# Tile 1's half of the second convolution columns placed behind tile 0's first expert queries

**Trace summary.** How to read it: one execution, slowest core, us unless ns; L and a number is a source line. 1 busy time by engine, 2 the same in 40 slices (tenths; PEclk the granted TensorE clock), 3 DMA queues, 4 the chain that set the end, 5 groups by cost and what they waited for, 6 DMA issues and landing times.

```text
span 1880.7 us, 18965 instructions
## 1 busy us (share of the span) xinstructions
PE 1629.8 (87%) x6220; PEld 953.4 (51%) x6220; DVE 1051.8 (56%) x2696; ACT 555.5 (30%) x1672; POOL 639.2 (34%) x532
## 2 busy tenths in 40 slices
PE   9999999998788888887887779897888898877776
PEld 7888886985334444444443236653444444422232
DVE  4112202224777766676776654766577667677664
ACT  1111000101333433333333333433233433333432
POOL 1000000001554543444555430243444444454552
PEclk9999999999999999999999999998999999999999
DMA  9444233565999999999999996899999999999997
GB/s 253 126 122 167 97 135 134 182 251 211 420 422 421 421 421 417 416 417 417 412 417 405 422 360 225 323 389 367 407 421 421 421 422 420 422 419 422 404 422 294
DMA packets 153071, 642.55 MB, mean 342 GB/s; under 512 B 9987, under 2 KB 50067, under 8 KB 87180
## 3 DMA queue, kind: packets, MB, share of 16 engines
q0 software_dynamic: 74976, 540.92, 69.8%
q1 hardware_dynamic: 77996, 100.42, 16.1%
HBM read 640.19 MB, written 1.11 MB: 341 GB/s over the span
## 4 chain that ended last, share of the span: by engine, by line
PE 41%; DMA 35%; DVE 8%; issue 7%; ACT 5%; POOL 3%; SPq 1%; DVEq 0%; POOLq 0%; ACTq 0%
DMA arena<-in_peer_uv,arena 33%; PE ps L1206 14%; PE ps L862 9%; DVE arena L1665 5%; PE ps L885 4%; PE ps L850 3%; PE ps L1083 3%; POOL arena L568 3%; PE ps L910 2%; PE ps L839 2%; DMA wbuf<-in_peer_w_q 1%; ACT arena L720 1%; PE ps L1140 1%; ACT arena L715 1%; DMA wbuf<-in_w_in 1%
## 5 line engine op out<-in xcount | busy, mean ns | idle before, releaser
L1206 PE MATMUL ps<-arena 128*128 128x512 f32 x2048 | 959.8, 613 | 215.3 <-ACT arena L720 214.2
L568 POOL DMA_INDIRECT arena<-in_peer_uv,arena x512 | 627.9, 1226 | 1030.8 <-PE ps L1206 571.0
L1665 DVE CUSTOM_DVE_ANT_0 arena<-xn,arena 128x1024 f32<-128x1024 f32 x512 | 622.1, 1224 | 373.2 <-DMA arena<-in_peer_uv,arena 362.2
L1206 PEld LDWEIGHTS ps<-arena 128*128 128x128 f32 x2048 | 377.3, 193 | 743.4 <-issue 386.7
L710 ACT ACTIVATE arena<-arena 128x2 f32<-128x2 f32 x252 | 51.3, 204 | 808.0 <-DVE arena L1665 807.9
L720 ACT ACTIVATE arena<-const,arena 128x128 f32<-128x128 f32 x504 | 174.7, 393 | 8.2
L862 PE MATMUL ps<-hT,wbuf 128*128 128x256 f32 x704 | 153.0, 379 | 1.1 <-DMA wbuf<-in_w_in 1.1
L862 PEld LDWEIGHTS ps<-hT,wbuf 128*128 128x128 f32 x704 | 133.4, 190 | 19.7 <-issue 1.5
L715 ACT ACTIVATE arena<-arena 128x1 f32<-128x1 f32 x504 | 121.3, 288 | 8.2
L1083 PEld LDWEIGHTS ps<-hT,wbuf 128*128 128x128 f32 x736 | 89.8, 195 | 30.3 <-issue 17.8
L1083 PE MATMUL ps<-hT,wbuf 128*128 128x128 f32 x736 | 90.5, 278 | 11.5 <-DMA wbuf<-in_peer_w_q 10.6
(11 more groups left out here) (196 smaller groups left out, 1157.0 us busy)
## 6 DMA issues: line engine op xcount, KB each, us to landing
wbuf<-in_w_in SPq DMA_DIRECT2D x36, 512.0 KB, 6.6
wbuf<-in_w_in SPq DMA_DIRECT2D x7, 2048.0 KB, 8.3
wbuf<-in_conv_w_in SPq DMA_DIRECT2D x6, 2048.0 KB, 7.9
wbuf<-in_peer_w_q SPq DMA_DIRECT2D x6, 2048.0 KB, 10.8
arena<-in_peer_uv,arena POOLq DMA_INDIRECT x512, 12.3
wbuf<-in_attn_w_qkv SPq DMA_DIRECT2D x3, 2048.0 KB, 28.3
arena<-in_attn_w_o SPq DMA_DIRECT2D x3, 2048.0 KB, 13.6
wbuf<-in_w_out SPq DMA_DIRECT2D x2, 2048.0 KB, 10.8
```

The lines of the kernel that those rows point to most:

```text
L568: pool.indirect_dma_start(ring[:, e % RING], None, A["peer_uv"], bass.IndirectOffsetOnAxis(ap=expert[:, unit % 2, e:e + 1], axis=0))\
L1206: last = mm(ps[t][:, s * 512:(s + 1) * 512], diag[:, e % RING], ring[:, e % RING, D + s * 512:D + (s + 1) * 512], start=False, stop=False, ...
L1665: last = nc.vector.tensor_tensor_reduce(out=ring[:, e % RING, 0:D], in0=xn[:, v // PEER_HEADS], in1=ring[:, e % RING, 0:D], scale=1.0, sca ...
```

**Old kernel.**

| what | before |
|---|---|
| median of three executions | 1880.18 us |
| profiled execution, and its span | 1882.52 us, 1880.7 us |
| busy: TensorE, VectorE, ScalarE, GpSimd | 1629.8, 1051.8, 555.5, 639.2 us |
| bytes moved, mean rate | 642.55 MB, 342 GB/s |
| chain that ended last: TensorE, transfers, VectorE, issue | 41%, 35%, 8%, 7% |

**Task.**

```python
def _short_conv_mixer(x, w_in, w_conv, w_out):
    gate_b, gate_c, h = jnp.split(x @ w_in, 3, axis=-1)
    y = lax.conv_general_dilated(gate_c * h, w_conv[:, None, :].astype(h.dtype), window_strides=(1,),
        padding=((CONV_WIDTH // 2, CONV_WIDTH // 2),), dimension_numbers=("NWC", "WIO", "NWC"),
        feature_group_count=D_MODEL)
    return (gate_b * y) @ w_out

def _peer(xn, w_q, subkeys, u_tab, v_tab):
    ...
    q = (t @ w_q).reshape(n_tok, PEER_HEADS, 2, SUB_DIM)
    sc = jnp.einsum("thpd,hpnd->thpn", q, subkeys).astype(jnp.float32)
    sv, si = lax.top_k(sc, PEER_TOPK)
    ...
    top_v, pos = lax.top_k(cand, PEER_TOPK)
    idx = jnp.take_along_axis(cidx, pos, axis=-1)
    g = jax.nn.softmax(top_v, axis=-1)
    ...
        u = jnp.take(u_tab, ic, axis=0)
        h = jnp.einsum("cd,ced->ce", xc, u)
        a = gc.astype(xc.dtype) * jax.nn.gelu(h, approximate=False)
        return jnp.einsum("ce,ced->cd", a, jnp.take(v_tab, ic, axis=0))
```

**Patch.** The second half of the columns of the three groups is computed for tile 0 alone (`near`; 129 tokens where the taps need a neighbour), and its other tokens (`late`) behind tile 0's first queries. These three weights have a place of their own (`late_w`), which is also the place of ring tiles 2 to 7. The output products of tile 1 move into slots 6 to 16 of the first expert layer, a quarter of a half at a time. Query part 2 of that layer moves into its loop as well. The fills of the three buffers are renumbered, and two slot tables, which both expert layers use, change.

```diff
@@ -76,21 +76,22 @@
-FILLS = ([0] + [3] * 3 + [1] * 9, [3] * 4 + [1] * 11, [3] * 4 + [1] + [2] * 2 + [1] * 6)
-QUERY_FILLS = (((0, 10), (1, 11), (2, 10)), ((0, 12), (2, 12), (1, 14)))
-FREED_BY = {(0, 10): ("queries", 6), (1, 11): ("queries", 7), (2, 10): ("queries", 8),
-            (0, 11): ("q2", 3), (2, 11): ("q2", 4), (1, 12): ("kv2", 4)}
-KV_FILL, Q_FILLS, OUT_FILL = (1, 12), ((0, 11), (2, 11)), (1, 13)
-MIXER_FILLS = (((0, 7), (1, 7)), ((1, 10), (2, 9)))
+FILLS = ([0] + [3] * 3 + [1] * 8, [3] * 4 + [1] * 10, [3] * 4 + [1] + [2] * 2 + [1] * 5)
+QUERY_FILLS = ((None, (0, 9), (1, 10), (2, 9)), ((0, 11), (2, 11), (1, 13)))
+FREED_BY = {(0, 9): ("queries", 7), (1, 10): ("queries", 8), (2, 9): ("queries", 9),
+            (0, 10): ("q2", 3), (2, 10): ("q2", 4), (1, 11): ("kv2", 4)}
+KV_FILL, Q_FILLS, OUT_FILL = (1, 11), ((0, 10), (2, 10)), (1, 12)
+MIXER_FILLS = (((0, 7), (1, 7)), ((1, 9), (2, 8)))
+NEAR = P + 1
 PARTS = ((0, 0), (0, 0), (1, 0), (2, 0), (3, 0), (0, 1), (1, 1), (2, 1), (3, 1))
 NPARTS = len(PARTS)
-PART_SLOTS = {2: (1, 2, 4, 5), 3: (15, 18, 19, 20), 4: (27, 29, 31, 33), 5: (42, 44, 46, 48), 6: (52, 54, 56, 58),
+PART_SLOTS = {2: (1, 2, 4, 5), 3: (17, 18, 19, 20), 4: (27, 29, 31, 33), 5: (42, 44, 46, 48), 6: (52, 54, 56, 58),
               7: (62, 64, 66, 68), 8: (71, 73, 75, 77)}
-OUT_SLOTS = (7, 8, 9, 11, 12, 13, 16, 17)
+OUT_SLOTS = (6, 7, 9, 10, 12, 13, 14, 16)
 QUERY_AT = {n: (part, m) for part, at_groups in PART_SLOTS.items() for m, n in enumerate(at_groups)}
 QUERIES_OUT_AT = {at_groups[-1] + 1: part for part, at_groups in PART_SLOTS.items()}
 KEYS_AT = {at_groups[-1] + 2: part for part, at_groups in PART_SLOTS.items()}
@@ -241,10 +242,13 @@
         merged = at(2048, KC, SEQ)
         wpool = at(4096, 4, P)
-        gate_c = at(4608, 4 * SEQ)
-        cu = at(5632, 4, SEQ + 2)
-        cacc = at(6664, 4, SEQ)
-        cT = at(7688, KC, SEQ)
+        late_w = [at(4112 + 4096 * i, KC, 512) for i in range(3)]
+        gate_c = at(16400, 4, SEQ)
+        cu = at(17424, 4, SEQ + 2)
+        cacc = at(23296, 4, SEQ)
+        gate_c1 = at(25344, 4, P)
+        cacc1 = at(25856, 4, P)
+        cT = at(26368, KC, SEQ)
         ring = at(16, RING, 2 * D)
         pqT = at(16416, 2, 4, P)
...
@@ -420,6 +427,14 @@
             return (products.rearrange("p (m t) -> p m t", m=4)[:, half], pqT[:, buf, half],
                     keyed.rearrange("p (m n) -> p m n", m=4)[:, half], scores[:, t, 4 * c + half.start:4 * c + half.stop])
+        def near_columns(src, n):
+            return src[:].rearrange("p (m t) -> p m t", m=4)[:, :, 0:n]
+        def late_columns(i):
+            return (psB[:, 0:512], psC[:, 512:1024], psB[:, 512:1024])[i].rearrange("p (m t) -> p m t", m=4)
         def tile_columns(n, t):
             return TURNED_TO[n][t][:].rearrange("p (c t) -> p c t", c=KC)
@@ -470,21 +485,23 @@
                 sp.dma_start(wbuf[:, 2, 4:8], cols(A["w_proj_b"][0], j * 512, 512)).then_inc(w_landed[2], 16)
             load(0, 7, cols(A["w_out"][0], 0, 512))
             load(1, 7, cols(A["w_out"][0], 512, 512))
-            for j in range(2):
-                load(0, 8 + j, cols(A["conv_w_in_2"][0], j * 512, 512))
-                load(1, 8 + j, cols(A["conv_w_in_2"][0], D + j * 512, 512))
-                load(2, 7 + j, cols(A["conv_w_in_2"][0], 2 * D + j * 512, 512))
-            load(1, 10, cols(A["conv_w_out_2"][0], 0, 512))
-            load(2, 9, cols(A["conv_w_out_2"][0], 512, 512))
+            load(2, 7, cols(A["conv_w_in_2"][0], 2 * D, 512))
+            sp.wait_ge(mixed_done, 1)
+            for i, first in enumerate((D, 2 * D, 0)):
+                sp.dma_start(late_w[i], cols(A["conv_w_in_2"][0], first + 512, 512)).then_inc(late_landed[i], 16)
+            load(0, 8, cols(A["conv_w_in_2"][0], 0, 512))
+            load(1, 8, cols(A["conv_w_in_2"][0], D, 512))
             sp.wait_ge(xn_done, step(1, 1))
             sp.dma_start(subk, A["subk"][0].rearrange("p (c n) -> p c n", c=16)).then_inc(subk_loaded, 16)
             sp.dma_start(gain_row[:], A["ffn_norm_g_2"][0].partition_broadcast(P)).then_inc(gain_loaded, 16)
+            sp.dma_start(w4, cols(A["peer_w_q_2"][0], 0, 512)).then_inc(w4_landed, 16)
+            load(1, 9, cols(A["conv_w_out_2"][0], 0, 512))
+            load(2, 8, cols(A["conv_w_out_2"][0], 512, 512))
+            load(*QUERY_FILLS[0][1], cols(A["peer_w_q_2"][0], 512, 512))
+            for c in (2, 3):
+                load(*QUERY_FILLS[0][c], cols(A["peer_w_q_2"][0], c * 512, 512))
             qkv = A["attn_w_qkv_2"]
-            sp.dma_start(w4, cols(A["peer_w_q_2"][0], 3 * 512, 512)).then_inc(w4_landed, 16)
-            for c, (b, use) in enumerate(QUERY_FILLS[0]):
-                load(b, use, cols(A["peer_w_q_2"][0], c * 512, 512))
             load(*Q_FILLS[0], cols(qkv, 0, 512))
             load(*KV_FILL, cols(qkv, D, 512))
             load(*Q_FILLS[1], cols(qkv, 512, 512))
@@ -547,13 +564,11 @@
             nc.gpsimd.memset(uT[:], 0.0).then_inc(pads_zero, 1)
             pool.wait_ge(att1_done, 16)
             pool.dma_start(wpool, A["w_pool"][0].rearrange("g c d -> c g d")).then_inc(wpool_loaded, 16)
+            pool.wait_ge(pooled_done, 1)
             nc.gpsimd.memset(cu[:], 0.0).then_inc(pads_zero, 1)
             def gathers(layer):
-                if layer == 0:
-                    for b, use in MIXER_FILLS[1]:
-                        pool.wait_ge(chunk_done[b], ONE + use + 1)
-                else:
+                if layer:
                     pool.wait_ge(x_added, 7)
                 for unit in range(UNITS * layer, UNITS * (layer + 1)):
                     pool.wait_ge(expert_ready, unit + layer + (1 if unit == UNITS * layer else 2))
@@ -562,6 +577,8 @@
                             pool.wait_ge(expert_ready, unit + layer + 2)
                         if unit == UNITS and g == RING_GROUPS - 1:
                             pool.wait_ge(max2_done, 2 * HEADS2)
+                        if unit == 0 and 0 < g < RING_GROUPS:
+                            pool.wait_ge(late_done, g)
                         for e in range(g * GROUP, (g + 1) * GROUP):
                             pool.wait_ge(ring_free, unit * TOPK + e + 1)
                             pool.sem_inc(pool_waited, 1)
@@ -665,11 +682,11 @@
                 turned_out(1, t, PF_CONV)
-            for j in range(2):
-                act.wait_ge(chunk_done[1], ONE + 9 + j)
-                if j:
-                    act.wait_ge(conv_done, 1)
-                nc.scalar.activation(gate_c, (psB, psD)[j][:], ACT.Copy).then_inc(gc_copied, 1)
+            act.wait_ge(chunk_done[1], ONE + 9)
+            nc.scalar.activation(gate_c, psB[:].rearrange("p (m t) -> p m t", m=4), ACT.Copy).then_inc(gc_copied, 1)
+            act.wait_ge(near_done, 1)
+            act.wait_ge(conv_done, 1)
+            nc.scalar.activation(gate_c[:, :, 0:NEAR], near_columns(psD, NEAR), ACT.Copy).then_inc(gc_copied, 1)
             def softmax_exp(unit):
                 act.wait_ge(topk_done, unit + (ONE + 1))
@@ -747,7 +764,7 @@
                     if n == UNITS * UNIT_GROUPS - SINGLES - 2:
                         gate_diagonals(base + v)
                     for out, when in ((queries_out, QUERIES_OUT_AT), (scores_out, SCORES_OUT_AT)):
-                        if n in when and (layer or when[n] > 2):
+                        if n in when:
                             out(layer, when[n])
                     if g == 5 and v < UNITS - 1:
                         softmax_exp(base + v + 1)
@@ -771,12 +788,13 @@
             act.wait_ge(x_added, 3)
             norm(3, 0)
             turned_out(2, 0, None)
-            for part in range(2):
-                queries_out(0, part)
-                scores_out(0, part)
+            queries_out(0, 0)
+            scores_out(0, 0)
+            act.wait_ge(late_done, 1)
+            nc.scalar.activation(gate_c1, late_columns(0), ACT.Copy).then_inc(gc_copied, 1)
             softmax_exp(0)
-            queries_out(0, 2)
-            scores_out(0, 2)
+            queries_out(0, 1)
+            scores_out(0, 1)
             peer(0)
             turned_out(3, 1, PF_ATT)
             keys_out(1)
@@ -840,15 +858,17 @@
                               hT[:, k, t * P:(t + 1) * P], start=(k == 0), stop=(k == KC - 1))
                 return last
-            def mixer(n, t, j, src, halves=None):
+            def mixer(n, t, j, src, halves=None, first=0, count=KC):
                 b, use = MIXER_FILLS[n][j]
                 pe.wait_ge(w_landed[b], landed_value(b, use))
-                for k in range(KC):
+                for k in range(first, first + count):
                     if halves is not None and k in (0, KC // 2):
                         pe.wait_ge(halves, 1 if k == 0 else 2)
                     last = mm(ps[t][:, j * 512:(j + 1) * 512], src[:, k, t * P:(t + 1) * P], wbuf[:, b, k],
-                              start=(k == 0), stop=(k == KC - 1))
```

(98 more changed lines are left out.)

**Effect.** Run time went down by 0.64%.

The changed kernel takes 1868.15 us in the median (1866.75 to 1868.91, four executions) against 1879.74 us for the kernel before beside it. The ratio is 0.9936 (95% interval 0.9924 to 0.9948), about 12 us faster.

The account below looks back on a forecast made before the run. TensorE was taken to bound the kernel up to the first gathers, transfers from 452 us on. The terms -20 + 5 + 2 - 7 gave -20 us, so 1860 us, range 1851 to 1871.

Parts of the forecast that it names:

- The earlier start: Ahead of the first keys: three column products narrowed to tile 0, 41.4 us to 21.5, so gathers start 20 us earlier.
- One load already paid for: Among layer 0's first gathers: two 2.1 MB query loads, one there already, so only one new, costing 5 us.
- TensorE's fuller slots: First 21 expert slots: sixteen carry an extra product of 1.7 to 1.8 us, nearing the gathers' 5 us; 2 us added.
- The second layer's stall: Second expert layer, slot 15: late query load held TensorE; issued after slot 10, wanted at slot 17, 7 us back.
- a starved ring: Both expert layers: query load late in layer 0 too, filled TensorE starves the ring; about 1890 us, slower given 0.04.

**Why the range held and the size did not.**

The main cause of the outcome: the first gathers start 21.6 us earlier (430.58 for 452.13 us), since half of three column products moved behind the first queries, and about half of that is given back by two weight loads of 2.1 MB that now run among the gathers. 20 us were forecast, about 12 were won (ratio 0.9936).

**The earlier start (forecast 20 us): right.** The columns took 35.6 us where they had taken 55.3. With the late columns put ahead of the first queries, and all else kept, the kernel took 1882.5 us (ratio 1.0011), 14 us slower than the change for a start 16 us later. The place of those columns carries the gain.

**One load already paid for (forecast 5 us lost in all): wrong, and the largest miss.** The forecast counted two loads among the gathers, and took one off because the kernel before issued one 2.2 us ahead of its first gather. That one was free. With it cut to an eighth in the kernel before, the time stayed (ratio 1.0003, 0.9994 to 1.0012): the first dot product came 4.4 us sooner, but TensorE's first weighted sum only 1.0 us, no more than the first gather of that trace, because it waited for ScalarE, which first copied the third query part's scores. Then the transfers ran at 338 instead of 423 GB/s from 470 to 480 us, as no gather could be issued between 461 and 471 us. Both loads of the change are new, and together they are paid: with an eighth of their bytes the kernel took 1859.8 us, 8.3 us less than the change (4 to 12 by the intervals), and its first expert layer, from the first gather to near the layer's end, 669.8 us instead of 678.7, for 3.67 MB that take 8.7 us at 421 GB/s. For the whole 4.19 MB the 8.9 us of the traces make about 10 us. The first layer of the changed kernel is 10.6 us longer than before.

**TensorE's fuller slots (forecast 2 us): about nothing.** TensorE worked without a pause from 450 to 490 us, yet with six of the eight output quarters left out of the loop (10.3 us of its work) the ratio was 0.9937 against 0.9936, and the first layer 0.9 us shorter, within what single traces vary. Nor was the dip of the transfers at 490 to 510 us (358 GB/s, 3 us of their time) a cause: with one query part moved ahead it was gone (421 GB/s), and the first layer took 678.3 us instead of 678.7.

**The second layer's stall (forecast 7 us back): mechanism right, size about half.** The wait for the query load is gone with the new slots, and with the old slots in that layer it is back, 10.1 us of TensorE. But from the end of the first layer to the end of the kernel the traces with the new slots took 755.3 to 757.9 us and those with the old ones 759.6 to 761.0, so 3 to 4 us are won. Part of the stall is lost elsewhere: the 79 us ahead of it run at 388 instead of 398 GB/s. The time of the kernel with the old slots (1869.3 us, ratio 0.9942) is 1.1 us above the change, with an interval that reaches to 5.

In the traces the sum is -21.6 + 10.6 - 3.9 = -14.9 us. The medians are 11.6 us apart, since the profiled execution of before was 2.8 us above its median and that of after 0.5 us below; in which stage those 2.8 us lie is not known. The two misses, the load counted as paid and the whole stall counted as gain, both made the forecast too fast; the somewhat earlier start and the slots that cost nothing made up for a part. So 1868 us came 8 us above the forecast of 1860, and within 1851 to 1871 because the range was wide. The slower outcome that it named, a starved ring, did not come about: no wait for a query load shows in the first layer, where seven slots lie between the output half that frees the buffer and the first use.

**What to carry to other kernels.**

In this kernel a load in a stage that the transfers fill cost its bytes, though other engines were busy too; ahead of the stage, where the first sum waited for other work than the gathered rows, it cost nothing. So ask of each load what waits for the transfers at that moment, not how near to the stage it is. And before work is taken off an engine that looks full, see whether the whole stage gets shorter by it: a dip of the transfers behind a stretch in which they were ahead isn't a loss. To size one stage, compare that stage in several traces; here that told 3 to 4 us where the times of whole executions could not.

**What the runs showed that was not expected.**

A load that shares the stream takes far longer to land than its bytes: the two query loads of the change landed 28.4 us after issue (2 MB each), where the convolution's output weights of the same size, without gathers beside them, had taken 8.3 us before. First the convolution's weights, 380 to 420 us in the kernel before, then the issues of 500 to 600 us in the changed kernel (KB of one, median us to landing):

```profile
wbuf<-in_conv_w_out SPq DMA_DIRECT2D x2, 2048.0 KB, 8.3
```

```profile
wbuf<-in_peer_w_q SPq DMA_DIRECT2D x2, 2048.0 KB, 28.4
arena<-in_peer_uv,arena POOLq DMA_INDIRECT x37, 14.0
```

The gathers of that stretch took 14.0 us where the median of the whole run is 12.5. The total stayed at 408 GB/s in this stretch, so the load and the gathers share one stream and its price is about its bytes, not the 28 us. While the two loads ran, from 506 to 563 us, the two queues moved (packets, MB, share of the transfer engines):

```profile
q0 software_dynamic: 2622, 19.13, 81.6%
q1 hardware_dynamic: 2078, 4.19, 19.5%
```

The loads' queue (q1) had nearly as many packets as the gathers' (q0), of about a quarter of their size. The Trainium skill (DMA: Bandwidth & Descriptors, section "Queues, rings and completion order") says that each DMA engine goes round the queues that have work, a packet at a time; the 2078 packets beside 2622 agree with such turns.
